# A spill store moved two loads later, and the taps of a depthwise convolution dealt out differently over the projection tiles

**Profile.** The page is one execution under the profiler, slowest core; times in us unless marked ns, Lnnn a source line. Parts: engine busy times, 40 slices in busy tenths (PEclk is TensorE's granted clock), DMA queues, the critical chain, the costliest instruction groups (busy, mean ns, idle before and its releaser), DMA issues. The chain is left out here.

```text
span 1117.8 us, 32050 instructions
## 1 busy us (share of the span) xinstructions
PE 1014.2 (91%) x14407; PEld 912.6 (82%) x14407; DVE 646.9 (58%) x954; ACT 426.8 (38%) x708; POOL 407.3 (36%) x372
## 2 busy tenths in 40 slices
PE   5699999999789999993699989999999998789997
PEld 3399999999689889973699989999999888357685
DVE  5430079584464221353678878888888883466532
ACT  5451101101242343122366655565556552533311
POOL 7111222111114331212456545656666663322110
PEclk9799999999999999995699999999999998889999
DMA  9613322111122110000000000000000000631131
GB/s 360 246 39 116 120 76 76 38 38 39 38 81 81 38 38 1 1 1 10 2 4 4 4 13 4 4 4 4 4 4 4 4 4 4 263 152 56 57 113 57
DMA packets 30036, 61.46 MB, mean 55 GB/s; under 512 B 3352, under 2 KB 21444, under 8 KB 28748
## 3 DMA queue, kind: packets, MB, share of 16 engines
q1 hardware_dynamic: 29900, 59.42, 14.8%
HBM read 49.68 MB, written 9.73 MB: 53 GB/s over the span
## 5 line engine op out<-in xcount | busy, mean ns | idle before, releaser
L681 PE MATMUL ps<-input_rounded,weights_rounded 128*128 128x386 f32 x768 | 264.3, 344 | 4.1 <-DVE input_rest L788 2.8
L683 PE MATMUL ps<-input_rounded,weights_rest 128*128 128x386 f32 x768 | 260.5, 339 | 0.0
L682 PE MATMUL ps<-input_rest,weights_rounded 128*128 128x386 f32 x768 | 260.1, 339 | 0.0
L1402 POOL TENSOR_TENSOR arena<-arena,lvl 128x512 f32<-128x512 f32 x108 | 139.4, 1305 | 76.6 <-ACT arena L1319 46.5
L681 PEld LDWEIGHTS ps<-input_rounded,weights_rounded 128*128 128x128 f32 x768 | 145.2, 189 | 11.2 <-issue 9.1
L470 POOL TENSOR_TENSOR weights_rest<-arena,weights_rounded 128x2048 fp32r<-128x2048 f32 x16 | 74.5, 4659 | 210.3 <-ACT weights_rounded L515 210.3
L682 PEld LDWEIGHTS ps<-input_rest,weights_rounded 128*128 128x128 f32 x768 | 145.3, 189 | 0.7 <-issue 0.3
L683 PEld LDWEIGHTS ps<-input_rounded,weights_rest 128*128 128x128 f32 x768 | 145.3, 189 | 0.0
L1118 PE MATMUL ps<-arena 64*64 64x64 f32 x2880 | 106.8, 225 | 18.2 <-issue 14.7
L1118 PEld LDWEIGHTS ps<-arena 64*64 64x64 f32 x2880 | 95.3, 138 | 23.8 <-issue 17.1
L1128 PE MATMUL ps<-arena 64*64 64x64 f32 x2880 | 106.6, 225 | 4.9 <-DVE arena L1528 4.6
(11 more groups left out here) (241 smaller groups left out, 1715.6 us busy)
## 6 DMA issues: line engine op xcount, KB each, us to landing
arena<-in_w_in SPq DMA_DIRECT2D x16, 1024.0 KB, 5.6
arena<-in_ada_w SPq DMA_DIRECT2D x7, 1024.0 KB, 5.6
mix_scratch<-zc SPq DMA_DIRECT2D x4, 1158.0 KB, 9.4
out<-arena SPq DMA_DIRECT2D x9, 512.0 KB, 2.6
zc<-in_x_sample SPq DMA_DIRECT2D x4, 1024.0 KB, 8.8
hT<-in_ada_w SPq DMA_DIRECT2D x4, 1024.0 KB, 12.0
zc<-in_w_out SPq DMA_DIRECT2D x4, 1024.0 KB, 8.1
arena<-in_x_sample SPq DMA_DIRECT2D x8, 512.0 KB, 3.5
```

What stands on the lines that cost most here:

```text
L681: pe.matmul(o, w_hi[:, k, cut], hi_of_h[:, k, cols_b], start=(k == 0), stop=False)
L682: pe.matmul(o, w_hi[:, k, cut], lo_of_h[k][:, cols_b], start=False, stop=False)
L683: last = pe.matmul(o, w_lo[:, k, cut], hi_of_h[:, k, cols_b], start=False, stop=(k == KT - 1))
L1402: pool.tensor_tensor(Um[l % 3], UT, lvl[:, l, :].unsqueeze(1).to_broadcast([P, 2 * PAIRS, C]), ALU.mult).then_inc(q_um[l], 1)
```

**Starting point.**

- median of 3 runs: 1119.6 us (1118.93 to 1119.69)
- time of the profiled execution: 1119.6 us
- its span in the profile: 1117.8 us
- TensorE matmul busy: 1014.2 us (91%)
- TensorE weight load busy: 912.6 us (82%)
- VectorE busy: 646.9 us (58%)
- ScalarE busy: 426.8 us (38%)
- GpSimd busy: 407.3 us (36%)
- mean granted TensorE clock: 0.96

**Computes.**

```python
h = rms_norm(x, p['g_pre']) * (1.0 + scale) + shift
z = h @ p['w_in']
za, zb, zc, gc = jnp.split(z, [OFF_B, OFF_C, OFF_G], -1)
...
u1, u2, gb = jnp.split(zb, 3, -1)
u = conv_seq(u1 * jax.nn.sigmoid(u2), p['conv_b'], latent, False) + p['conv_b_bias']
u = layer_norm(u, p['ln_b_g'], p['ln_b_b'], LN_EPS)
yb = jax.nn.silu(u) * jax.nn.silu(gb)
...
yc = (yg + bonus.reshape(bn, t, W_C)).astype(dt) * jax.nn.silu(gc)
out = jnp.concatenate([ya, yb, yc], -1) @ p['w_out']
```

**Change tried.** The first gate-c spill (T4, T5) is issued behind the load of weight piece 4 instead of piece 3, and the second (T6, T7) behind piece 5. The number of taps after each of the 12 tiles u1, u1, gb, gb, xa, xa, cg, cg, bg, bg, ga, ga is changed; their sum stays 62, and so do their order and their waits.

```diff
-                    if (kind, k) == ("z", 3):
+                    if (kind, k) == ("z", 4):
                         spill(4, T[:, 4:6, :], s_gc, 2, s_sg)
+                    if (kind, k) == ("z", 5):
                         spill(6, T[:, 6:8, :], s_gc, 4, s_sg)
...
-                taps_after = dict(zip(range(U1, MIX0), (8, 8, 8, 8, 7, 7, 3, 3, 4, 3, 2, 1)))
+                taps_after = dict(zip(range(U1, MIX0), (5, 6, 6, 6, 7, 7, 3, 3, 6, 6, 4, 3)))
```

**Forecast.** Until the mix tiles TensorE was taken to set the pace. A stall of 4.6 us for the second GLU plus 1.3 us at the convolution's end made 5.9 us, thus 1125.5 us, range 1122.0 to 1128.5.

**After the run.** The kernel now needs 1.0% more time.

The changed kernel took 1130.6 us (median of 4 runs, 1130.49 to 1131.49) against 1119.26 us for the kernel before, a ratio of 1.0104 with a 95% interval of 1.0089 to 1.012. It is slower by 11.3 us, about double what was forecast, and above the range. The span of the profiled execution is 1129.3 us. TensorE, ScalarE, VectorE and GpSimd execute as many instructions as before.

What follows compares the result with a forecast made beforehand.

Steps and rivals of the forecast that it cites:

- Where the stall lies and what carries it: After the first gb tile: taps wait for the second spill until 166 to 168 us, delaying the second GLU and TensorE.
- the hold-up by GpSimd: At the first taps after the spill: GpSimd's subtraction holds them until 168.8 us; stall 4.6 us, 2.8 us without it.
- a weight load delayed by the spill: Case at the wait for the second GLU: the spill delays a weight load, making the stall 6 us or more.
- The clock: Behind the stall for the second GLU: no lower clock was priced; the stall counted only at its length, 4.6 us.
- Two more narrow taps at the end: End of the convolution: three taps instead of one add two narrow ones, some 0.65 us each, 1.3 us on the path.
- No gain from lighter tap groups between: Between the stall and the convolution's end: lighter tap groups buy nothing, since TensorE does not wait for VectorE there.

**Why the prediction was wrong.**

**The cause.** The change lets the second gate-c spill go out behind the load of weight piece 5. The first tap waits for both spills, and the second GLU stands behind the taps on VectorE, so TensorE can't reuse its PSUM half. TensorE stood 6.0 us for VectorE's second GLU and then ran for about 6 us at the lower clock, which cost another 3.0 us: 9.0 of the 11.5 us between the two profiled spans. With the spills alone moved the kernel took 1.0102 of the time before; with the taps alone dealt out anew 0.9995. With the spills as late as in the change but no tap ahead of the second GLU it took 1.0017 (1.0001 to 1.0034), without any stall there.

**Where the stall lies and what carries it: right.** The prediction had the taps idle until the spill lands at 166 to 168 us, and TensorE wait for the second GLU after the tile that ends at 168 us. The first tap operation began at 166.1 us, 10.1 us after the spill's issue, and the tile ended at 168.4 us.

**Its size, the hold-up by GpSimd: too small by 1.4 us.** It was put at 4.6 us, with all taps held until GpSimd's subtraction ends at 168.8 us; 6.0 us were measured. Two things were left out of that sum. The spill shares the DMA with weight piece 5, whose load took 7.5 us instead of 6.7. With the 0.25 us by which the stage began later, rounding and subtraction moved 1 us later, and the subtraction ended at 169.7 us, 0.8 us behind the forecast. The prediction named this case, a weight load delayed by the spill, at 6 us or more, but did not put it into the sum. And the centre tap's own work is not wholly hidden under the hold-up: the operation took 4.16 us and ended 0.6 us after the subtraction. (The prediction also set 4.8 us for a held-up tap against 0.5 us for a free one; the rows give about 0.65 us for a free one, the figure that its sum does use: four took 2.64 us.) With the subtraction put behind the second GLU the centre tap took 0.88 us, the stall was 2.7 us and the kernel 1.0038 of the time before. In the Trainium skill, "SBUF — State Buffer", section "SBUF: two separate sides", the port pair that GpSimd shares with certain VectorE operations is an exclusive lock held for a whole instruction, and the loser blocks fully. The durations agree: 4.16 us beside a subtraction that was running, 0.88 us without one.

**The clock: the step that failed.** The sum took a stall at its own length and added nothing for the matmuls behind it. The granted clock fell to 0.50 (1.2 GHz) during the 6.0 us in which TensorE stood, and was 1.00 again only after it had worked for 6 us: 3.0 us more. With 30 extra matmuls put into the stall, at an unchanged wait, the clock stayed at 1.00 and the tile took 18.99 instead of 21.66 us, the kernel 1.007 of the time before instead of 1.0104. The page "TensorE: Matmul & The Clock Gate" of the Trainium skill, section "HAM oscillation — how this bites in real kernels", tells of the same chain, there with waits for DMA: TensorE idles for its input, the clock is throttled, and the next matmuls run at half rate. The trace agrees, with a wait for VectorE: 8 matmuls in 2 us instead of 13. The trace of the kernel before could have warned, since its own wait of 4.6 us at the end of the convolution is followed by such a fall. In its stretches the granted clock, the third figure from the end, is 0.71 and then 0.86:

```profile
290.00:294.00 4.00, 1.72 (x3) 1.11 (x4) 2.23 (x2) 0.00 (x0) 1.90 (x1) 0.71 0.00 0
294.00:298.00 4.00, 4.00 (x19) 3.39 (x19) 0.96 (x1) 1.73 (x2) 0.00 (x0) 0.86 0.00 0
```

**Two more narrow taps at the end: right in the trace, not seen in the time.** The prediction put them at 1.3 us on the path. TensorE's wait for the last tap grew from 4.6 to 5.9 us. But the kernel with the taps alone changed took 0.9995 (0.9981 to 1.001) of the time before, an interval that ends at 1.1 us more. So the 1.3 us are shown as a wait and not as a slowdown. In the one profile of that kernel the layer norm begins 3.2 us later and the span is 1.7 us longer, so later stages took part of it back; why is open.

**No gain from lighter tap groups between: right.** Between 140 and 285 us TensorE was busy throughout, at the full clock, with the taps in either deal and the spills where they had been. The lighter first group did shorten the stall that the spills brought, from 8.8 to 6.0 us.

**The whole.** 5.9 us were forecast and 11.3 measured, 11.5 between the two profiled spans. Of the 5.6 us missing there, 3.0 are the lower clock behind the stall, 1.4 the longer hold-up, and 0.5 the clock behind the last wait, which was low for 3.8 us of work instead of 2.9. The rest, 0.25 us before the stage and 0.4 us behind the layer norm, has no tested cause. The 0.5 us may be chance: behind waits of the same length the clock stayed low for very different times (see the last section).

**What to carry to other kernels.**

A wait placed in the middle of an in-order engine's queue delays all that stands behind it: before moving a store, look which work of the waiting engine the critical one needs next, and put that ahead of the wait (here one GLU ahead of the taps took the stall away with the store as late as before). Price a new stall of TensorE at its length plus the matmuls behind it at the lower clock, here 6.0 + 3.0 us and 2.7 + 1.8 us, take the second part as uncertain by about 1 us (waits of equal length were followed by losses that far apart), and look for the granted clock behind waits of like length in the trace that you have. When two engines' operations collide, see which of the two is waited for, and let the other come second.

**What the runs showed of the hardware.**

- The granted clock falls behind short stalls as well, and not at once. A stall of 2.7 us passed at 1.00, and so did the first 1.5 us of work behind it; then the clock was 0.50 from about 172.1 to 175.5 us. In the stall of 6.0 us it fell after some 5 us and was 0.50 for the first 6 us of work. The losses behind the stalls of 2.7, 6.0 and 8.8 us were 1.8, 3.0 and 2.8 us, one profile each.
- The length of a wait alone does not set what the clock costs. Behind two waits of 4.58 us for the last tap, TensorE's matmuls were back at full speed after 2.9 us in the kernel before and after 5.1 us with the spills alone moved. Behind waits of 5.9 us it was 3.2 us with both spills behind weight piece 4, 3.8 us in the changed kernel and 5.4 us with the taps alone changed. From the end of the wait to the first reciprocal of the layer norm this made 10.4 to 11.7 us for the same work.
- Work that nobody needs kept the clock up: 5.43 us of matmuls in the stall, then 0.78 us of idling, and the clock stayed at 1.00.
- A VectorE operation that meets GpSimd's subtraction takes nearly the rest of it on top of its own time. The centre tap began 3.5 us before the subtraction's end and took 3.3 us more, 4.16 us against 0.88 us. In the run in which GpSimd waited, 12 tap instructions took 10.36 us against 6.01 us, 4.35 us more, beside a subtraction of 4.57 us.
